# A hybrid encoder step on one core: reordered queues, earlier first units, and two heads in one instruction

## The chip, the core and the metric

The kernel runs on one core of a Trainium2 chip. Each of the core's engines (TensorE for matrix products, VectorE, ScalarE, GpSimd, and SyncE, which only issues transfers) works through its own list of instructions in order; what one needs from another it waits for with semaphores. The metric is the time of one execution on the device, in microseconds (us); less is better.

## The reference, cut to what matters

One layer of an encoder is computed for 16 meta tokens and 512 prompt frames together, and for 64 sampled frames over a cache of 528 rows: 592 columns of width 1024, all in fp32.

```python
hn = rms_norm(h, g_attn);  aq, ak, av, bq, bk, bv = split(hn @ w_qkv)    # 3072 wide
aq, ak = partial_rope(aq), partial_rope(ak)
# 4 differential heads: softmax(q1 k1) - lam * softmax(q2 k2), times v
# 8 stick-breaking heads:
z = q @ k * HEAD_DIM ** -0.5
log_1m = where(mask, log_sigmoid(-z), 0)
after = cumsum(log_1m, reverse=True) - log_1m
a = where(mask, exp(log_sigmoid(z) + after), 0) @ v
h = h + concat(rms_norm(a_out), rms_norm(b_out)) @ w_o
# PEER: 8 heads, each the best 16 of 128 x 128 experts by two sets of sub-keys
pre = einsum('thkd,td->thk', u[expert], x);  act = gelu(pre) * gate
h = h + einsum('thk,thkd->td', act, v[expert]);  y = rms_norm(h, g_final)
```

The keys and values of all tokens are outputs too.

## The kernel before, in words

All products that need full precision are split: an operand is rounded to a high part (by ScalarE) and a remainder (by VectorE), and TensorE makes three products. `hi_part` and `lo_part` do this for one 1024 x 128 tile of weights; two slots hold split tiles, so the next tile is split while one is multiplied. SyncE (SP) issues most loads; GpSimd (POOL) issues the gathers and some stores, and copies small pieces.

The stages, in order of time:

- **Projection**, to 251 us. 24 weight tiles, in the order of `QKV_TILES`: for each differential head its q, k and v tile, then the tiles of the stick-breaking heads. A tile is 48 matmuls in two halves of 24 over 296 columns each; `take_half` (VectorE) moves a half out of PSUM and multiplies it by the row factor of the norm, which TensorE spreads over the partitions by ten matmuls in the middle of tile 2. `beside(i)` puts other work of TensorE behind matmul i of a tile: the turning of values (`turn_values`, whose tail needs a `vs_t` copy of GpSimd), the scores of a differential head (`a_scores`, from tile 5 on), its transposes and values, the means of a norm. The rope of a head takes twelve transfers on SP, three instructions of VectorE (`rope`) and four transfers back; GpSimd then copies the sampled keys and stores the keys. What VectorE does at tile u is written out by hand: the remainder of tile u + 1, the maxima, `take_half(u, 0)`, the softmax of a differential head, at every third tile the rope, `take_half(u, 1)`.
- **Stick-break**, to 346 us. 16 pairs of heads' units, j = 0 to 15; the k rows are cut in four kinds of unit of 336, 416, 400 and 512 columns. For a pair TensorE makes the logits (`b_logits`), ScalarE `Abs`, `Exp` and `Ln` (`b_units`), VectorE `softplus`, `log_high` and `log_low`, TensorE the sums (`b_sums`), ScalarE the exponential `prob`, TensorE the values (`b_values`). TensorE's order at step j is: logits of pair j (they wait for `prob` of pair j - 3, whose PSUM banks they take), sums of pair j - 2, values of pair j - 3. Each elementwise step is done for one head after the other. The first logits stand at matmul 42 of tile 22, and at matmuls 14 and 40 of tile 23; ScalarE does the first units behind its work for tile 22, VectorE's part comes after its work for tile 23.
- **Output product, query product and norms**, to 530 us, untouched by the change but for `nm_factor`.
- **Up stage**, to 1186 us. 128 tiles of experts: three products of 128x384 per chunk (L1118), `Gelu` on ScalarE. VectorE makes the routing beside it and reduces rows that GpSimd gathers (`gathered`, in the order of `OPS`, paced by `DOT_LINE`); up to tile 112 the gates are scattered by one-hot matmuls and stored. SP loads weights four tiles ahead, and from tile 114 on the first group of gates (`load_gates(0, piece)`, four pieces) and from tile 119 the first four tiles of `v` (`load_v`).
- **Down stage**, to 1766 us. 128 tiles of `v`, of which three in four are split (`SPLIT`) as the weights are: `product` (activations times gates), `p_high` and `p_low`, `v_high` and `v_low`, 18 matmuls; the fourth is a plain fp32 tile of 12 longer ones. Gathered rows go on beside it. The first parts stand after the loop over the up tiles:

```python
            product(0)
            product(1)
            product(2)
            p_low(0)
            v_low(0)
            p_low(1)
```

## Time and profile before

| | |
|---|---|
| time of three runs, us | 1781.24 median, 1778.58 to 1785.48 |
| the profiled execution, us | 1781.97; span of its instructions 1780.2 |
| busy: TensorE, VectorE, ScalarE, GpSimd | 1709.8 (96%), 1377.7 (77%), 760.6 (43%), 640.2 (36%) |
| moved by DMA | 482.15 MB, mean 271 GB/s |

The span is from the first to the last instruction of the profiled execution, the rest of its time lies around it. A busy share is an average over all stages. In the rows below a time is in us from the span's start, followed by the length; `x` counts instructions that were joined into one row; in brackets stands how long the engine had been idle and what ended that. PEclk is the granted clock of TensorE: 1.00 is 2.4 GHz and 0.50 is 1.2 GHz.

### The profile page before, as it was taken

How to read it: one execution, taken by the hardware profiler on the slowest of the kernel's cores; microseconds unless marked ns; L12 is line 12 of the kernel's file. 1: busy time of each engine (PE TensorE's matmuls, PEld its weight loads, DVE VectorE, ACT ScalarE, POOL GpSimd, SP SyncE). 2: the span in 40 equal slices, each digit the busy share in tenths (PEclk: the TensorE clock that was granted, in tenths of full speed). 3: DMA queues.
4: the chain of work that ended last, by engine and by line, in shares of the span. 5: the costliest groups of instructions: out<-in, count | busy, mean ns of one | idle time of the engine just before them, and what ended most of it. 6: DMA issues, size and time to landing. Idle time of an engine off the chain costs nothing.

```text
span 1780.2 us, 26215 instructions
## 1 busy us (share of the span) xinstructions
PE 1709.8 (96%) x9663; PEld 1480.4 (83%) x9663; DVE 1377.7 (77%) x2584; ACT 760.6 (43%) x1522; POOL 640.2 (36%) x416
## 2 busy tenths in 40 slices
PE   6999999999999999999999999989999999999996
PEld 6888887799998999999999999876767676677664
DVE  4455434556788889999999998678778878787788
ACT  4234446634444334336788877332222222222222
POOL 1000000000001445553222555555566666656572
PEclk9999988999999999999999999999999999999998
DMA  7323210222225999998888999999999999999995
GB/s 247 106 79 105 61 50 1 68 84 65 82 83 172 360 358 356 355 353 288 280 284 299 339 363 370 392 358 378 375 400 382 394 390 391 404 401 389 401 369 205
DMA packets 157694, 482.15 MB, mean 271 GB/s; under 512 B 15984, under 2 KB 54896, under 8 KB 154496
## 3 DMA queue, kind: packets, MB, share of 16 engines
q1 hardware_dynamic: 100528, 272.51, 42.0%
q0 software_dynamic: 57040, 207.98, 31.7%
q8 instruction: 77, 1.26, 0.3%
q14 instruction: 49, 0.40, 0.1%
HBM read 421.59 MB, written 56.75 MB: 269 GB/s over the span
## 4 chain that ended last, share of the span: by engine, by line
PE 76%; DVE 13%; DMA 6%; ACT 2%; issue 1%; SPq 1%; POOL 0%; ACTq 0%; DVEq 0%; POOLq 0%
PE ps L1140 21%; PE ps L1118 18%; PE ps L697 10%; PE ps L1149 8%; PE ps L1055 6%; PE ps L1106 4%; PE ps L859 3%; DVE w_lo L1521 3%; DVE ring L1931 3%; DMA raw<-w_tiles 2%; DMA ring<-u_rows,idx_b 2%; DVE hot L1912 1%; DMA g_in<-gates_scattered 1%; DMA v_buf<-v_rows 1%; PE ps L856 1%
## 5 line engine op out<-in xcount | busy, mean ns | idle before, releaser
L1118 PE MATMUL ps<-md_hi,w_hi 128*128 128x384 f32 x1024 | 356.6, 348 | 20.8 <-DVE w_lo L1521 20.6
L1118 PE MATMUL ps<-md_hi,w_lo 128*128 128x384 f32 x1024 | 344.5, 336 | 0.0
L1118 PE MATMUL ps<-md_lo,w_hi 128*128 128x384 f32 x1024 | 344.4, 336 | 0.0
L677 POOL DMA_INDIRECT ring<-u_rows,idx_a x128 | 198.6, 1552 | 363.6 <-DVE dots L1931 251.6
L677 POOL DMA_INDIRECT ring<-v_rows,idx_a x128 | 223.8, 1748 | 139.0 <-DVE acc L1941 108.3
L1521 DVE TENSOR_TENSOR w_lo<-raw,w_hi 128x1024 fp32r<-128x1024 f32 x176 | 215.3, 1223 | 61.8 <-ACT w_hi L1447 38.8
L1931 DVE CUSTOM_DVE_ANT_0 ring<-ring,x_n 128x1024 f32<-128x1024 f32 x192 | 229.9, 1222 | 9.9 <-DMA ring<-u_rows,idx_b 8.1
L1941 DVE SCALAR_TENSOR_TENSOR acc<-ring,actg,acc 128x1024 f32<-128x1024 f32 x188 | 234.7, 1282 | 0.0
L1118 PEld LDWEIGHTS ps<-md_hi,w_hi 128*128 128x128 f32 x1024 | 193.3, 189 | 28.3 <-DVE w_lo L1521 27.5
L1140 PE MATMUL ps<-w_hi,p_hi 128*128 128x512 f32 x576 | 193.3, 417 | 8.8 <-DVE w_lo L1999 8.5
L1118 PEld LDWEIGHTS ps<-md_lo,w_hi 128*128 128x128 f32 x1024 | 193.5, 189 | 0.0
L1118 PEld LDWEIGHTS ps<-md_hi,w_lo 128*128 128x128 f32 x1024 | 193.1, 189 | 0.0
L1490 ACT CAST w_hi<-v_buf 128x1024 fp32r<-128x1024 f32 x96 | 100.4, 1046 | 199.0 <-PE ps L1140 193.6
L1999 DVE TENSOR_TENSOR w_lo<-v_buf,w_hi 128x1024 fp32r<-128x1024 f32 x96 | 117.4, 1223 | 86.5 <-ACT w_hi L1490 86.4
L1140 PE MATMUL ps<-w_hi,p_lo 128*128 128x512 f32 x576 | 181.9, 397 | 0.0
L1140 PE MATMUL ps<-w_lo,p_hi 128*128 128x512 f32 x576 | 180.5, 395 | 0.0
L1149 PE MATMUL ps<-v_buf,act_in 128*128 128x512 f32 x360 | 159.4, 592 | 0.5 <-DMA v_buf<-v_rows 0.5
L1140 PEld LDWEIGHTS ps<-w_hi,p_hi 128*128 128x128 f32 x576 | 108.0, 189 | 50.0 <-issue 26.8
L1479 ACT CAST p_hi<-act_in 128x384 fp32r<-128x384 f32 x90 | 46.2, 513 | 216.2 <-DVE act_in L1981 216.2
L1447 ACT CAST w_hi<-raw 128x1024 fp32r<-128x1024 f32 x127 | 132.3, 1042 | 13.7 <-DMA raw<-w_tiles 13.4
L1466 ACT ACTIVATE act_st<-ps 128x384 f32<-128x384 f32 x112 | 55.2, 493 | 185.2 <-PE ps L1118 185.0
L677 POOL DMA_INDIRECT ring<-v_rows,idx_b x64 | 109.4, 1709 | 68.0 <-DVE acc L1941 41.3
(275 smaller groups left out, 3313.8 us busy)
## 6 DMA issues: line engine op xcount, KB each, us to landing
raw<-w_tiles SPq DMA_DIRECT2D x176, 512.0 KB, 5.8
v_buf<-v_rows SPq DMA_DIRECT2D x128, 512.0 KB, 10.8
gates_scattered<-g_st SPq DMA_DIRECT2D x24, 1024.0 KB, 6.6
g_in<-gates_scattered SPq DMA_DIRECT2D x32, 768.0 KB, 14.8
activated<-act_st SPq DMA_DIRECT2D x112, 192.0 KB, 4.5
act_in<-activated SPq DMA_DIRECT2D x28, 768.0 KB, 12.1
xh<-x_t SPq DMA_DIRECT2D x16, 296.0 KB, 4.4
kv_t<-qkv SPq DMA_DIRECT2D x12, 296.0 KB, 4.4
```

The costliest lines, as they stand in the source:

```text
L677: pool.indirect_dma_start(ring[slot][:], None, u_rows if table == "u" else v_rows, bass.IndirectOffsetOnAxis(ap=idx, axis=0)).then_inc(gat ...
L697: mm = nc.tensor.matmul(ps[:, bank + h, 0:width], w[:, slot, kc, :], x[:, kc, c0:c0 + width], start=(m == 0), stop=(m == 23))
L1055: mm = nc.tensor.matmul(ps[:, 2 * slot + h, 0:HQ], w[:, slot, kc, :], x[:, kc, h * HQ:(h + 1) * HQ], start=(kc == 0 and j == 0), stop=(kc ...
L1118: mm = nc.tensor.matmul(ps[:, slot, 0:ND], w[:, slot, kc, :], x[:, kc, :], start=(kc == 0 and j == 0), stop=(kc == KC - 1 and j == 2))
L1140: mm = nc.tensor.matmul(ps[:, 2 + 2 * t + h, :], p[:, q % 3, t * P:(t + 1) * P], v[q % 2][:, 512 * h:512 * h + 512], start=(i == 0 and n = ...
L1149: mm = nc.tensor.matmul(ps[:, 2 + 2 * t + h, :], acts(i)[:, t * P:(t + 1) * P], v_buf[i % V_SLOTS][:, 512 * h:512 * h + 512], start=False, ...
L1447: nc.scalar.copy(w_hi[:, n % 2], raw_u[k]).then_inc(hi_ready, 1)
L1490: nc.scalar.copy(v_hi[q % 2], v_buf[i % V_SLOTS][:]).then_inc(v_hi_ready, 1)
L1521: TT(w_lo[:, slot], raw[:, slot] if src is None else src, w_hi[:, slot].bitcast(F32), SUB).then_inc(w_split, 1)
L1931: nc.vector.tensor_tensor_reduce(rows, rows, x_n[:, blk], 1.0, 0.0, MULT, ADD, dots[:, blk, k:k + 1]).then_inc(gath_used, 1)
L1941: nc.vector.scalar_tensor_tensor(dst, rows, by, dst, MULT, ADD).then_inc(gath_used, 1)
L1999: TT(v_lo[q % 2], v_buf[i % V_SLOTS][:], v_hi[q % 2].bitcast(F32), SUB).then_inc(v_ready, 1)
```

## The change

It has these parts:

- The second rounding of weights (tile 2) and its remainder stand ahead of the root of the norm.
- `take_half(u, 1)` stands ahead of the rope. GpSimd copies the sampled values of a head before it waits for that head's rope, and copies and stores its keys after (`SAMPLED` tells in which order copies count).
- The logits of pairs 0, 1 and 2 stand at matmul 4 of tile 22 and at matmuls 4 and 34 of tile 23; the wait for the means of the last differential head moves to the start of tile 23. ScalarE's units of pair 0 stand ahead of the last mean's logarithm, and VectorE's three steps of pair 0 (`first_units`) ahead of `take_half(23, 0)`. Their results go to a buffer of their own, `log_first`, in place of stored keys, so VectorE first waits for the key stores.
- `Abs`, `Exp`, `Ln`, `prob`, `softplus`, `log_high` and `log_low` each take both heads of a pair in one instruction (one per piece of a unit), over two PSUM banks where they read PSUM. Semaphores count pairs.
- `nm_factor` of a stick-breaking norm stands behind the units of its step.
- The first group of gates comes in eight pieces at tiles 114 to 121, the first `v` tiles at 120 to 123.
- `product(0)` and `product(1)` are made at up tile 126, and `p_high`, `v_high`, `p_low` and `v_low` of down tile 0 and the p parts of tile 1 at up tile 127. `v_high(0)` waits for up tile 126 alone.

```diff
-SAMPLED = [w for w in QKV_TILES if w // 4 in (1, 2, 4, 5)]
+SAMPLED = [8, 4, 9, 5, 10, 6, 11, 7] + [w for w in QKV_TILES if w // 4 in (4, 5)]
...
+G_FIRST = 8
...
+        log_first = [at(f"log_first{k}", [P, 2, U_COLS[0]], F32R, region + 5 * T * 4 + 8 * U_COLS[0] * k) for k in range(2)]
...
-        t_abs = [at(f"t_abs{k}", [P, 512], F32, xh_off + 2048 * k) for k in range(4)]
+        t_abs = at("t_abs", [P, 4, 512], F32, xh_off)
...
+        def logs_of(part, u, h):
+            if u == 0 and h < 2:
+                return log_first[part]
+            return (log_hi, log_lo)[part][u][:, (h // 2) % LOG_BUFS[u]]
...
             def load_gates(grp, piece):
-                buf, b0 = grp % 2, piece * (N_GB // 4)
+                per = N_GB // (G_FIRST if grp == 0 else 4)
+                buf, b0 = grp % 2, piece * per
...
-                if G_END + 2 <= i < G_END + 6:
+                if G_END + 2 <= i < G_END + 2 + G_FIRST:
                     load_gates(0, i - G_END - 2)
-                if G_END + 7 <= i < G_END + 11:
-                    load_v(i - G_END - 7)
+                if G_END + 8 <= i < G_END + 12:
+                    load_v(i - G_END - 8)
...
-                if w // 4 == 1:
-                    pool.wait_ge(rot_back, 64 * c + 64)
-                    nc.gpsimd.tensor_copy(k_cache[:, c, KP:T], qkv[:, w, KP:T]).then_inc(samples_copied, 1)
-                    pool.dma_start(kv_out[0][:, c, :], qkv[:, w, :]).then_inc(ak_stored, 16)
-                elif w // 4 in (2, 5):
+                if w // 4 in (2, 5):
                     nc.gpsimd.tensor_copy(vs_t[:, c + w // 20 * 4, N_META:80], qkv[:, w, KP:T]).then_inc(samples_copied, 1)
...
+                if w // 4 == 2:
+                    pool.wait_ge(rot_back, 64 * c + 64)
+                    nc.gpsimd.tensor_copy(k_cache[:, c, KP:T], qkv[:, 4 + c, KP:T]).then_inc(samples_copied, 1)
+                    pool.dma_start(kv_out[0][:, c, :], qkv[:, 4 + c, :]).then_inc(ak_stored, 16)
...
                     if n == N_QKV - 1:
                         pe.wait_ge(a_out, NA)
+                        pe.wait_ge(nm_ln, 2 * AH)
...
-                    if i == 42 and n == N_QKV - 2:
+                    if i == 4 and n == N_QKV - 2:
...
-                        pe.wait_ge(nm_ln, 2 * AH)
+                        b_logits(0)
+                    if i == 4 and n == N_QKV - 1:
                         pe.wait_ge(vt_taken, 16)
-                        b_logits(0)
-                    if i == 14 and n == N_QKV - 1:
                         b_logits(2)
-                    if i == 40 and n == N_QKV - 1:
+                    if i == 34 and n == N_QKV - 1:
...
+            hi_part(2, 0, 2)
             act.wait_ge(n1["sum"], 1)
...
+                k, b = 2 * j % 4, bank_of(2 * j)
+                act.wait_ge(b_z, 2 * j + 2)
+                if j >= 2:
+                    act.wait_ge(b_lo, 2 * j - 2)
+                for rows, o, n in UNITS[j % 4]:
+                    e = nc.scalar.activation(t_abs[0:rows, k:k + 2, o:o + n], ps[0:rows, b:b + 2, o:o + n], ACT.Abs)
+                e.then_inc(b_abs, 1)
+                act.wait_ge(b_abs, j + 1)
+                for rows, o, n in UNITS[j % 4]:
+                    t = t_abs[0:rows, k:k + 2, o:o + n]
+                    e = nc.scalar.activation(t, t, ACT.Exp, scale=-1.0)
+                e.then_inc(b_exp, 1)
...
+                    first = 2 * (j - B_LAG)
+                    k, b = first % PROBS, bank_of(first)
+                    act.wait_ge(b_cum, first + 2)
+                    if first >= PROBS:
+                        act.wait_ge(b_av, first - PROBS + 2)
+                    for rows, o, n in UNITS[b_at(first)[1]]:
+                        e = nc.scalar.activation(prob[0:rows, k:k + 2, o:o + n], ps[0:rows, b:b + 2, o:o + n], ACT.Exp)
+                    e.then_inc(b_prob, 2)
...
+                if i == N_EXP - 1:
+                    p_high(0)
+                    v_high(0)
+                    p_high(1)
                 act.wait_ge(u_done, i + 1)
...
+            lo_part(2, 0)
             dve.wait_ge(n1["std"], 2)
...
-            lo_part(2, 0)
...
+            def softplus(j):
+                k, b = 2 * j % 4, bank_of(2 * j)
+                dve.wait_ge(b_ln, j + 1)
+                for rows, o, n in UNITS[j % 4]:
+                    t = t_abs[0:rows, k:k + 2, o:o + n]
+                    last = nc.vector.scalar_tensor_tensor(t, ps[0:rows, b:b + 2, o:o + n], 0.0, t, ALU.max, ADD)
+                last.then_inc(b_soft, 1)
...
+            def first_units():
+                dve.wait_ge(ak_stored, 16 * AH)
+                for part in (softplus, log_high, log_low):
+                    part(0)
...
+                if u == N_QKV - 1:
+                    first_units()
                 take_half(u, 0)
...
+                take_half(u, 1)
                 if u % 3 == 0 and 0 < u <= 3 * AH:
                     if u == 3:
                         dve.wait_ge(tables_in, 16)
                     rope(u // 3 - 1)
-                take_half(u, 1)
...
+                if i == N_EXP - 2:
+                    product(0)
+                    product(1)
+                if i == N_EXP - 1:
+                    p_low(0)
+                    v_low(0)
+                    p_low(1)
...
-            product(0)
-            product(1)
             product(2)
-            p_low(0)
-            v_low(0)
-            p_low(1)
```

`log_high`, `log_low`, `b_sums` and `nm_factor` change in the same manner.

## Rows read from the trace of the kernel before

**Rows 1.** Timeline of TensorE, projection and stick-break: start, length, instruction, idle time before.

```profile
31.13 0.40 PE L697 MATMUL ps<-m_hi,w_hi 128*128 128x296 f32 x1 [2.49 <-DVE w_lo L1521]
...
52.92 0.40 PE L697 MATMUL ps<-m_hi,w_hi 128*128 128x296 f32 x1 [2.13 <-DVE qkv L1630]
...
58.05 0.28 PE L740 MATMUL ps<-cst,qkv 128*80 128x128 f32 x1 [2.29 <-POOL vs_t L654]
...
61.39 0.85 PE L770 MATMUL ps<-qkv 64*128 64x144 f32 x4
...
254.76 1.06 PE L859 MATMUL ps<-log_hi,ones_r 80*128 80x256 f32 x4 [3.28 <-DVE log_lo L1694]
...
260.79 2.08 PE L856 MATMUL ps<-qkv 64*128 64x512 f32 x4 [0.69 <-ACT prob L1328]
...
287.28 1.08 PE L928 MATMUL ps<-prob,v_nat 128*64 128x512 f32 x4
...
340.67 0.80 PE L859 MATMUL ps<-log_hi,ones_r 80*128 80x16 f32 x4 [2.27 <-DVE log_lo L1694]
```

**Rows 2.** Timeline of TensorE, end of the up stage.

```profile
1148.04 0.46 PE L1118 MATMUL ps<-md_hi,w_hi 128*128 128x384 f32 x1 [4.26 <-DVE w_lo L1521]
...
1191.93 1.19 PE L1140 MATMUL ps<-w_hi,p_hi 128*128 128x512 f32 x2 [5.47 <-DVE w_lo L1999]
```

**Rows 3.** Timelines of ScalarE, VectorE, SP and GpSimd, 24 to 57 us.

```profile
24.25 0.70 ACT L1174 ACTIVATE nsq<-xh 128x592 f32<-128x592 f32 x1 [0.84 <-DVE sq_sum L1529]
...
28.77 1.99 ACT L1161 CAST w_hi<-raw 128x1024 fp32r<-128x1024 f32 x2
...
40.68 1.05 ACT L1161 CAST w_hi<-raw 128x1024 fp32r<-128x1024 f32 x1 [9.12 <-PE ps L697]
...
47.20 1.05 ACT L1161 CAST w_hi<-raw 128x1024 fp32r<-128x1024 f32 x1 [4.88 <-PE ps L697]
...
37.29 0.78 DVE L1567 COPY factor<-ps 128x592 f32<-128x592 f32 x1 [6.21 <-PE ps L710]
...
50.23 0.77 DVE L1637 TENSOR_TENSOR r_own<-r_own,tab 64x592 f32<-64x592 f32 x1 [5.55 <-DMA r_rot<-qkv]
...
40.84 0.64 SPq L510 DMA_DIRECT2D r_own<-qkv  x1
...
56.58 0.23 POOL L651 COPY k_cache<-qkv 128x64 f32<-128x64 f32 x1 [30.59 <-DMA qkv<-r_own]
```

**Rows 4.** Timelines of ScalarE and VectorE, last pair of the stick-break stage.

```profile
334.81 0.68 ACT L1256 ACTIVATE qkv<-qkv 128x576 f32<-128x576 f32 x1
...
335.39 1.08 ACT L1272 ACTIVATE t_abs<-ps 128x512 f32<-128x512 f32 x2
...
338.05 1.29 DVE L1672 SCALAR_TENSOR_TENSOR t_abs<-ps,t_abs 128x512 f32<-128x512 f32 x2 [2.88 <-ACT t_abs L1284]
```

**Rows 5.** Windows: stretch, length, busy time and instructions per engine, PEclk, DMA share, GB/s.

```profile
32.20:35.60 3.40, 3.40 (x15) 3.40 (x15) 0.00 (x0) 0.00 (x0) 0.00 (x0) 0.50 0.47 145
...
254.76:277.86 23.10, 22.41 (x125) 19.05 (x125) 9.88 (x21) 10.49 (x27) 0.00 (x0) 0.50 0.00 1
...
284.45:297.57 13.12, 13.12 (x130) 10.56 (x129) 8.38 (x19) 10.60 (x26) 0.00 (x0) 1.00 0.00 1
```

**Rows 6.** Windows: end of the up stage, down stage.

```profile
1115.00:1175.00 60.00, 53.99 (x299) 52.85 (x298) 41.32 (x58) 18.69 (x26) 31.27 (x24) 0.97 1.03 396
...
1175.00:1190.00 15.00, 10.78 (x61) 10.14 (x59) 13.14 (x22) 3.65 (x7) 9.29 (x7) 0.98 0.77 256
...
1195.00:1740.00 545.00, 541.71 (x2018) 379.48 (x2017) 439.36 (x518) 136.54 (x184) 337.10 (x196) 1.00 1.02 389
```

**Rows 7.** Groups by form, ScalarE, stick-break stage: shapes, count, busy us, mean ns.

```profile
L1272 ACT ACTIVATE t_abs<-ps 128x512 f32<-128x512 f32 x8 | 4.3, 596 | 0.0
```

**Rows 8.** Chain that ended last, down stage: start, length, what.

```profile
1191.93 14.70 PE ps L1140 x54
...
1211.78 12.56 PE ps L1140 x54
```

More of the change, by code:

```diff
@@ L883, in logs @@
                 def logs(lg, v, rows, o, n):
-                    return lg[v][0:rows, (h // 2) % LOG_BUFS[v], h % 2, o:o + n]
+                    return logs_of(lg, v, h)[0:rows, h % 2, o:o + n]
                 if u == 0:
-                    for lg in (log_hi, log_lo):
+                    for lg in range(2):
                         for k2 in range(4, 0, -1):
@@ L896, in b_sums @@
                     for _, kt, o, n in GROUPS[u]:
-                        for lg in (log_hi, log_lo):
+                        for lg in range(2):
                             for k2 in range(4, kt, -1):
@@ L1345, in _ @@
                 for c in range(AH, KC - 1):
+                    if c < KC - 2 and j == 4 * (c - AH) + 11:
+                        nm_factor(c)
                     if j == 4 * (c - AH) + 7:
@@ L1715, in _ @@
                 for part in (softplus, log_high, log_low):
-                    for idx in (2 * j, 2 * j + 1):
-                        part(idx)
+                    if j >= 1:
+                        part(j)
             nm_scaled(AH + 1)
```

179 lines of the change are left out of this document (72 added, 107 removed).

## The prediction

> **What bounds the kernel now.** I read the page first: TensorE is busy for 96% of the span, VectorE 77%, ScalarE 43%, so time can go only where TensorE waits or runs at its lower clock. Next I read TensorE's timeline for its idle time. Of the 70 us in which it idles, the change can reach these waits: before projection tile 2, in the middle of tile 4 and in its tail, at the start and the end of the stick-break stage [rows 1], and at the end of the up stage (the 128 expert tiles of L1118) [rows 2]. Then I read the other engines' timelines beside each wait [rows 3, 4], to see what was late, and last the windows, for the granted clock and the DMA load [rows 5, 6]. The lower clock matters as much as the waits: after the 3.28 us wait at 251.48 TensorE runs at 0.50 until 277.9, though it hardly idles [rows 1, 5]. In the down stage (from 1191.9) it is busy for 541.7 of 545 us while the DMA engines move 389 GB/s at a share of 1.02 [rows 6]: two bounds close together.
>
> **The start of the projection.** ScalarE rounds tile 2's weights (`hi_part`) at 28.77, behind the root that waits for the sum of squares; the last square ends at 24.95 [rows 3]. Put there, the rounding ends at 26.0, VectorE's remainder (1.23 us, the length of `w_lo`) at 27.25, and tile 1 ends at 28.64, where the 2.49 us wait began. So this wait goes, and with it the half clock that follows it from 32.2 [rows 5]. Delayed by it are the square, the root and the reciprocal by nothing: they wait for TensorE's sum until 27.05, past 27.25 less the hand-over.
>
> Tile 2 then runs from 28.65. A tile takes 6.52 us (40.68 to 47.20, both released by TensorE); tile 2 took 9.55, of which I put 1.7 to the clock and 1.3 to the ten spread matmuls in its middle [rows 3]. The factor copy, at 37.29 before, comes at 28.65 + 3.26 + 1.3 = 33.2, 4.1 us sooner. Everything up to the first rope hangs on it in a row: two `take_half`, tile 3's remainder, tile 1's two `take_half`, then twelve transfers from 40.84 on SP, the rope at 50.23, and four transfers back, landed when GpSimd copies at 56.58 [rows 3]. Shifted by 4.1 they land at about 52.4.
>
> The wait inside tile 4 (2.13 us, for `take_half` queued behind the rope) goes, as `take_half` now stands ahead of it. Its tail waited 2.29 us for GpSimd's `vs_t` copy, queued behind the wait for the rope's return; with the copy first it needs only an eviction of tile 2. What is late next is the rope itself: the first scores need its return. TensorE would reach them at 28.65 + 7.8 (tile 2 with its spread) + 6.5 + 7.4 (tile 4 with its transposes, an estimate) + 1.4 (ten matmuls of tile 5) = 51.8, so they start at 52.4 instead of 61.39 [rows 1]: **9.0 us**. At worst another 1 us goes to the queue (SP's load of tile 6 stands behind the four transfers), at best the rope is no limit and it is 9.6. The later three ropes move by some 3 us to after `take_half`; their weights and scores have most of a tile (6.5 us and more) in hand, so I cost them at nothing.
>
> **The start of the stick-break stage.** Logits of pair 0 move from matmul 42 to matmul 4 of tile 22, ScalarE's units ahead of the last mean, and VectorE's three steps ahead of the first `take_half` of tile 23. By the lengths that the same steps have now (0.9 to 1.3 us each [rows 4]) I estimate that ScalarE then ends near 238 and VectorE, after the remainder of tile 24's weights, at some 247.5, 4 us before tile 23 does; only a delay over that would show. The sums, which waited until 254.76, can follow tile 23 at 251.48. Queued behind VectorE's new steps is only `take_half` of tile 23, whose result is needed after the tile. The new wait for the stored keys was met long before.
>
> From 251.48 to 277.86 TensorE did 26.4 us; its work from 254.76 is the first three pairs, and the same sequence at the upper clock takes 13.12 us, of which 1.0 is a block of values (L928, 287.28 to 288.29) that the first pass does not have [rows 1, 5]. One wait stays: logits of pair 3 need the exponentials of pair 0, 0.69 before; as one instruction over two heads they start after both sums, about 0.95. With 0.3 for two more such waits the stretch is 12.1 + 0.95 + 0.3 = 13.4, so **13.0 us** are gained. This needs the clock to stay up; if it falls as before, only the wait goes, and the gain is 2.
>
> **Pairs in one instruction.** One `Abs` of 512 columns takes 596 ns, two in a row 1.08 us, so the second costs 0.48: the engine already overlaps them [rows 4, 7]. As one instruction I estimate 1.02 to 1.08. But `Exp` must then wait for the whole `Abs`, and VectorE for both heads' `Ln`; so far it began after the first head's (338.05, while ScalarE still works) [rows 4]. In the steady part of the stage TensorE has no waits that would be saved, so nothing is gained; where the block of values (0.8 to 1.0 us) is shorter than the exponential of a pair (0.8 to 1.1 with hand-over), logits wait 0.15 to 0.4. I count three of 0.4 and two of 0.15: **1.5 us lost**, between 0 and 4.
>
> At the end nothing hides the chain. The exponentials end 0.35 later, the factor (0.68, at 334.81) no longer stands ahead of the last units, the three ScalarE steps cost 0.2 more, VectorE starts 0.5 later, and TensorE no longer starts on the first head alone, 0.6. The 2.27 us wait grows by **1.0** to 3.3 [rows 1, 4]. Of the waits shown all of 2.49 us and more were followed by half clock, and this one of 2.27 was not [rows 1, 2] (nor were some others of over 2 us in other stages); so I add **2.0** for the clock, between 0 and, as after 251.48, 12.
>
> The Trainium skill, VectorE: DVE Perf Modes, on the TRN2 errata, says that a fixed latency stands between instructions of VectorE and ScalarE, so that one large tile pays it once. By it the pairs would shorten the chain rather than lengthen it. The overlap speaks against that [rows 4, 7], and it is a rival below.
>
> **The end of the up stage.** TensorE waits for weights, 4.26 us at once and then less [rows 2]: it idles 6.0 of the 60 us from 1115 to 1175, and at a mean clock of 0.97 loses 1.8 more. The DMA engines are full there, 396 GB/s at a share of 1.03 [rows 6]. The gates now come in eight pieces of half the size and the `v` loads one tile later. The bytes ahead of the last weights stay, but for one `v` tile: 0.52 MB at 396 GB/s is 1.3 us. I take **1.5**; if the smoother order hides the stall it is 7.8, and if the last weights now meet the gates, -3.
>
> **The start of the down stage.** The 5.47 us wait is the chain product, high part, remainder, done after the last up tile. Now VectorE does it at tiles 126 and 127, beside TensorE's 4.2 us of tile 127. The wait falls to 0.2, and the first three split tiles, 14.70 us after the wait, need 12.56 [rows 2, 8]: 2.1 more. Next late is tile 1's remainder, queued behind VectorE's last three gathered rows and a product: I estimate 1.25. That makes **6.2 us**. Less time for loads before the stage costs 1.0: between 0, as the DMA engines moved only 256 GB/s from 1175 to 1190, and all 6, as behind that they have little in hand [rows 6].
>
> **Sum.** 9.0 + 13.0 - 1.5 - 1.0 - 2.0 + 1.5 + 6.2 - 1.0 = 24.2 us. The profiled execution took 1781.97 us, 1.8 more than its span, and 0.04% more than the median of the runs. So 1758 us.
>
> **Rivals.** (1) The clock still falls when the stick-break stage begins, at the 0.95 us wait for the exponentials. For it: TensorE stayed at 0.50 there for 23.9 us with hardly a wait. Against: from 277.9 on it held 1.00 through the same mix. It costs 11: 1769. (2) The stall for weights dissolves (7.8 instead of 1.5), or the pairs shorten the chain after all (the errata rule: no waits in the steady part, the last wait under 2.3 and no half clock, 4.5 back): 1752 to 1754. (3) The DMA engines take back what they are asked for sooner: both gains at the down stage vanish, 6.7: 1765. (4) Slower: the waits that the pairs add keep the clock at 0.50 through the stick-break stage. Each us at the lower level costs half a us. The other gains are about 14, so it decides from some 55 us at half clock (23.9 before); over the whole stage of some 90 us it gives 1790 or more. Against: after 277.9 there are waits on ScalarE's side, and no fall.
>
> **How the numbers follow.** Forecast 0.60 (its own range 1752 to 1766), rival 1 0.15, rival 2 0.13, rival 3 0.08, rival 4 0.04. From 1747 to 1771 only rival 4, the worse half of rival 1 and the best of rival 2 are left out, under 2 in 10. About 0.5%, 9 us, is what a measurement of this kernel can tell from no change. Faster by more means under 1773: all of the forecast and of rivals 2 and 3, most of rival 1, 0.91; within it 0.05, slower 0.04.
>
> **What would show it.** Right: no wait before tile 2 and in tile 4, the first scores near 52; sums directly behind tile 23 with a clock of 1.00 from 240 to 330; a wait of 3.3 us at the last pair; under 0.5 us between the last up tile and the first down tile. Wrong: half clock in the stick-break stage, waits of TensorE for `prob` or `log_lo` over 0.5 us in its steady part, weights still 6 us late at the end of the up stage, or longer waits on `g_in` and `v_buf` in the down stage.

## The result, and the profile after

| | before | after |
|---|---|---|
| median of 13 runs, us | 1782.3 (1778.58 to 1788.06) | 1770.61 (1765.24 to 1780.06) |
| the profiled execution, us | 1781.97, span 1780.2 | 1768.51, span 1766.7 |
| busy: TensorE, VectorE, ScalarE, GpSimd, us | 1709.8, 1377.7, 760.6, 640.2 | 1703.0, 1376.4, 756.7, 638.1 |

The ratio is 0.9936, 95% interval 0.9922 to 0.9949; the same kernel in a second session of four runs gave 0.9909 (0.9892 to 0.9925), 1766.47 us, 16.3 under the kernel before. So it is faster, at the upper edge of the range, but the gain of the medians, 11.7 us, is less than half of the 24.2 forecast. Three of the 13 runs stand apart at 1778 to 1780 us with a mean granted clock of 0.984 to 0.985, the other ten at 1765 to 1774 with 0.987 to 0.994; a likely reason, argued and not shown, stands in the account of the prediction.

The two profiled executions differ by 13.5 us. Stage by stage, each from the start times of TensorE's instructions:

| stretch | before, us | after, us | gained | forecast |
|---|---|---|---|---|
| start to the first scores | 61.39 | 52.26 | 9.1 | 9.0 |
| start to tile 7 (holds the line above) | 78.19 | 73.57 | 4.6 | 9.0 |
| end of tile 23 to the logits of pair 5 | 26.38 | 13.33 | 13.1 | 13.0 |
| from there to the output product | 68.87 | 73.43 | -4.6 | -4.5 |
| output product to up tile 112 | 761.60 | 764.02 | -2.4 | 0 |
| up tile 112 to the first down tile | 83.60 | 81.31 | 2.3 | 6.7 in all |
| first down tile to the end | 588.25 | 587.69 | 0.6 | |

The stick-break stage (third and fourth row) is as forecast to a tenth of a us. Three places are not: the way to tile 7, the stretch behind the output product, and all that follows tile 112. The timeline of TensorE after, projection:

```profile
52.26 0.97 PE L778 MATMUL ps<-qkv 64*128 64x144 f32 x8 [0.68 <-DMA qkv<-r_own]
...
59.27 0.37 PE L705 MATMUL ps<-m_hi,w_hi 128*128 128x296 f32 x1 [0.82 <-DVE qkv L1639]
...
62.49 0.33 PE L801 MATMUL ps<-cst,p_a 128*128 128x128 f32 x1 [2.43 <-DVE p_a L1616]
```

The waits before tile 2, in tile 4 and in its tail [rows 1] are gone, and the scores follow the rope's return at 52.26. But in tile 6 two waits are new, for VectorE's `take_half` and for the weighted probabilities `p_a`. Where they come from stands in the timelines of SP, ScalarE and VectorE after:

```profile
48.22 2.43 SPq L524 DMA_DIRECT2D qkv<-r_own  x4
50.69 0.58 SPq L495 DMA_DIRECT2D raw<-w_tiles  x1
...
55.00 1.05 ACT L1169 CAST w_hi<-raw 128x1024 fp32r<-128x1024 f32 x1 [5.32 <-DMA raw<-w_tiles]
...
56.08 1.23 DVE L1528 TENSOR_TENSOR w_lo<-raw,w_hi 128x1024 fp32r<-128x1024 f32 x1 [5.62 <-ACT w_hi L1169]
...
57.67 1.09 DVE L1599 TENSOR_REDUCE stat<-ps 128x2 f32<-128x288 f32 x2
...
61.65 0.78 DVE L1616 SCALAR_TENSOR_TENSOR p_a<-p_a,stat 128x144 f32<-128x144 f32 x2
```

Read it from the top: SP issues the load of tile 6 behind the rope's four return transfers; ScalarE idles 5.32 us for it, VectorE 5.62 us for ScalarE, and the maxima stand behind that remainder though the scores were done at 53.2. The kernel before had the same order, but its scores came only at 61.39, when the load had landed.

The timeline of TensorE after, stick-break stage:

```profile
246.77 0.54 PE L867 MATMUL ps<-log_first,ones_r 80*128 80x256 f32 x4
...
250.56 1.13 PE L864 MATMUL ps<-qkv 64*128 64x512 f32 x4 [0.96 <-ACT prob L1335]
...
320.39 0.61 PE L867 MATMUL ps<-log_hi,ones_r 80*128 80x16 f32 x3 [0.89 <-DVE log_lo L1675]
...
326.07 0.80 PE L867 MATMUL ps<-log_hi,ones_r 80*128 80x16 f32 x4 [2.43 <-DVE log_lo L1675]
```

The sums follow tile 23 with no wait (3.28 us in [rows 1]), the wait for the exponentials is 0.96 us where 0.95 was forecast, and the wait at the last pairs is 0.89 + 2.43 = 3.32 where 3.3 was. Three more waits for `prob` of 0.34 us and four of 0.12 to 0.17 stand between. The windows after (columns as in [rows 5]):

```profile
246.77:260.26 13.49, 12.24 (x126) 10.32 (x124) 9.11 (x11) 9.14 (x13) 0.00 (x0) 1.00 0.01 1
63.93:67.34 3.41, 3.41 (x13) 1.99 (x12) 1.17 (x3) 0.11 (x2) 0.10 (x1) 0.50 0.17 33
1097.71:1179.02 81.31, 73.22 (x402) 71.94 (x401) 56.68 (x81) 25.41 (x36) 39.24 (x29) 0.94 0.96 365
1168.00:1182.00 14.00, 13.70 (x61) 13.16 (x62) 12.53 (x22) 4.92 (x8) 4.29 (x3) 0.81 0.48 158
...
1097.71:1610.61 512.90, 499.78 (x1986) 369.50 (x1985) 404.37 (x496) 134.34 (x183) 307.02 (x188) 0.99 1.01 388
326.75:330.16 3.41, 3.41 (x14) 3.12 (x13) 0.00 (x0) 0.00 (x0) 0.00 (x0) 0.50 0.89 294
```

First row: the start of the stick-break stage at clock 1.00, where the kernel before had 0.50 [rows 5]. Second and last: the new waits in tile 6 and at the last pairs are each followed by half clock. Third to fifth are the seam, where the up stage ends and the down stage begins, and what follows it. From tile 112 to the first down tile TensorE has no wait at the first down tile, as forecast, but stands still before up tiles 121 and 126:

```profile
1139.46 0.69 PE L1126 MATMUL ps<-md_hi,w_hi 128*128 128x384 f32 x1 [2.31 <-DVE w_lo L1528]
...
1168.30 0.69 PE L1126 MATMUL ps<-md_hi,w_hi 128*128 128x384 f32 x1 [5.27 <-DVE w_lo L1528]
```

And the fifth row, tile 112 to down tile 96, has a twin in the kernel before, in these windows:

```profile
1108.33:1621.68 513.35, 498.93 (x1986) 368.81 (x1985) 404.50 (x497) 134.50 (x184) 307.85 (x188) 0.99 1.01 388
1177.00:1191.00 14.00, 8.78 (x50) 8.28 (x48) 12.46 (x21) 4.65 (x9) 9.76 (x7) 0.94 0.76 246
```

The same work took 513.35 us before and 512.90 after, at a DMA share of 1.01 and 388 GB/s in both, though a 5.5 us wait was taken away. At the seam itself, 14 us wide, the DMA engines moved 246 GB/s before and 158 after.

### The profile page after: what moved, and what is told of

It is laid out like the page before. It is cut to its first block, busy times and chain, and to the rows that moved or that the text cites. A ratio compares the mean times of both kernels' runs of the same rounds, so it can differ in the third digit from the quotient of the medians.

```text
span 1766.7 us, 26050 instructions
## 1 busy us (share of the span) xinstructions
PE 1703.0 (96%) x9663; PEld 1475.5 (84%) x9663; DVE 1376.4 (78%) x2524; ACT 756.7 (43%) x1442; POOL 638.1 (36%) x416
## 4 chain that ended last, share of the span: by engine, by line
PE 74%; DVE 15%; DMA 7%; ACT 2%; issue 2%; SPq 1%; ACTq 0%; DVEq 0%
PE ps L1148 20%; PE ps L1126 18%; PE ps L705 10%; PE ps L1157 8%; PE ps L1063 6%; PE ps L1114 4%; DVE w_lo L1528 3%; DVE ring L1945 3%; DMA raw<-w_tiles 3%; DMA g_in<-gates_scattered 2%; PE ps L867 2%; DVE hot L1926 1%; DMA v_buf<-v_rows 1%; PE ps L864 1%; PE ps L778 1%
## 5 line engine op out<-in xcount | busy, mean ns | idle before, releaser
L685 POOL DMA_INDIRECT ring<-v_rows,idx_a x128 | 219.7, 1717 | 140.7 <-DVE acc L1955 108.7
L1994 DVE TENSOR_TENSOR w_lo<-v_buf,w_hi 128x1024 fp32r<-128x1024 f32 x96 | 117.0, 1218 | 75.6 <-ACT w_hi L1462 75.5
## 6 DMA issues: line engine op xcount, KB each, us to landing
g_in<-gates_scattered SPq DMA_DIRECT2D x28, 768.0 KB, 16.3
act_in<-activated SPq DMA_DIRECT2D x28, 768.0 KB, 13.1
```

What stands on the lines that cost most here:

```text
L685: pool.indirect_dma_start(ring[slot][:], None, u_rows if table == "u" else v_rows, bass.IndirectOffsetOnAxis(ap=idx, axis=0)).then_inc(gat ...
L1994: TT(v_lo[q % 2], v_buf[i % V_SLOTS][:], v_hi[q % 2].bitcast(F32), SUB).then_inc(v_ready, 1)
```

## The experiments

All times are medians in us; each ratio is to runs of the kernel before on the same chip. Behind the first result, four sessions gave the runs: after_again, load_early, down_late and v_late; units_late, heads_all, le_vl and le_vl_gs; gates_old, gates_half, gates_sooner and best; gates_from2, gates_from2_down_late, best2 and best2_last. Times of one session can be set side by side, others by their ratios. "Tile 7" is the start of projection tile 7, "stick-break" is from the start of tile 23 to the output product, "tail" from up tile 112 to the end of the span; these columns are of one profiled execution each.

| kernel | time | ratio (95%) | tile 7 | stick-break | 112 to down | tail |
|---|---|---|---|---|---|---|
| before | 1782.3 to 1784.3 | 1 | 78.2 | 104.8 | 83.6 | 671.9 |
| changed kernel | 1770.6 | 0.9936 (0.9922 to 0.9949) | 73.6 | 96.3 | 81.3 | 669.0 |
| after_again | 1766.5 | 0.9909 (0.9892 to 0.9925) | 74.3 | 96.3 | 78.6 | 668.6 |
| load_early | 1767.2 | 0.9916 (0.9893 to 0.9938) | 68.3 | 94.7 | 81.0 | 676.1 |
| units_late | 1782.7 | 1.0001 (0.9984 to 1.0017) | 73.0 | 108.1 | 79.5 | 671.6 |
| heads_all | 1765.4 | 0.9900 (0.9877 to 0.9923) | 73.8 | 92.0 | 80.1 | 671.2 |
| down_late | 1772.6 | 0.9944 (0.9924 to 0.9964) | 74.2 | 104.7 | 84.6 | 672.1 |
| v_late | 1764.2 | 0.9891 (0.9874 to 0.9908) | 74.8 | 96.3 | 74.6 | 665.4 |
| gates_old | 1768.2 | 0.9922 (0.9897 to 0.9947) | 74.6 | 96.3 | 78.0 | 668.3 |
| gates_half | 1767.4 | 0.9910 (0.9876 to 0.9943) | 71.5 | 97.4 | 78.3 | 661.3 |
| gates_sooner | 1767.2 | 0.9893 (0.9872 to 0.9913) | 74.8 | 96.3 | 81.6 | 670.7 |
| gates_from2 | 1764.9 | 0.9903 (0.9883 to 0.9922) | 73.3 | 96.3 | 79.9 | 667.9 |
| gates_from2_down_late | 1766.5 | 0.9905 (0.9885 to 0.9925) | 73.6 | 101.8 | 84.5 | 667.4 |
| le_vl | 1757.9 | 0.9852 (0.9829 to 0.9874) | 68.9 | 97.8 | 75.5 | 671.4 |
| le_vl_gs | 1759.5 | 0.9869 (0.9850 to 0.9889) | 68.2 | 104.7 | 74.1 | 663.2 |
| best | 1752.4 | 0.9814 (0.9794 to 0.9834) | 67.9 | 93.5 | 76.4 | 662.3 |
| best2 | 1749.8 | 0.9823 (0.9807 to 0.9839) | 68.0 | 90.4 | 75.6 | 662.8 |
| best2_last | 1755.3 | 0.9846 (0.9828 to 0.9865) | 67.9 | 101.1 | 75.2 | 661.4 |

**The changed kernel again (after_again).**

> The changed kernel once more, to see which of its waits and clock falls are its own. Theory A (what was lost against the forecast is lost by the order of the queues): the waits before the softmax values in tile 6 (2.4 us), and before the last up tiles (5.3 and 2.3 us) come again within 1 us, with half clock behind the first. Rival (chance of one execution): the waits at the end of the up stage move by over 2 us, the first down tile starts over 2 us earlier or later against tile 112. The half-clock stretches at 559 and 808 us follow waits that are the same in both kernels; if they come and go between executions, they are no effect of the change.

The waits in tile 6 came again (0.91 and 2.44 us). At the end of the up stage the same transfers gave other waits, 0.9, 3.7 and 1.2 us at most in place of 2.3 and 5.3, and the first down tile came 2.7 us sooner after tile 112; yet the tail was 668.6 against 669.0. So that much of the seam is chance, and in these two executions it did not reach the end. From the output product to tile 112 it took 761.6 us, as before the change: the half clock behind a wait near 559 us was not there, that at 808 lasted 3.41 us and not 6.83. The 2.4 us lost there are chance too.

**The load of tile 6 (load_early).**

```diff
@@ move_out, ahead of the return of a rope
+                    if h == 0:
+                        load_tile(6)
                     sp.wait_ge(rope_done, h + 1)
@@ SP, projection
             for n in range(1, N_QKV + 2):
-                load_tile(n)
+                if n != 6:
+                    load_tile(n)
```

> SP issues the load of weight tile 6 ahead of the wait for the first rope instead of behind its four return transfers. Theory A: the load was late, VectorE's remainder of tile 6 stood in line for it and the maxima of the first head behind that; now the remainder is done before the first scores end (53.2), the maxima follow at 53.5, the weighted probabilities are ready near 59.5, the waits of 0.82 and 2.43 us shrink to under 0.6 together, no half clock follows, and tile 7 starts near 69.4 instead of 73.6: 4 us faster than the changed kernel, about 1767. Rival B (the chain maxima, exponentials, sums is simply too long for scores that come 9 us sooner): the 2.4 us wait stays above 1.5 us and tile 7 starts after 72.5.

Timelines of SP, ScalarE, VectorE and TensorE of this kernel:

```profile
44.45 0.44 SPq L495 DMA_DIRECT2D raw<-w_tiles  x1
...
50.01 1.05 ACT L1172 CAST w_hi<-raw 128x1024 fp32r<-128x1024 f32 x1 [0.37 <-PE ps L708]
...
53.61 1.09 DVE L1602 TENSOR_REDUCE stat<-ps 128x2 f32<-128x288 f32 x2
...
58.76 0.49 PE L804 MATMUL ps<-cst,p_a 128*128 128x128 f32 x3
```

The maxima come 4.1 us sooner, TensorE takes `p_a` at 58.76 without a wait, no half clock follows, and tile 7 starts 5.3 us sooner (9.9 us ahead of the kernel before): theory A. Up to tile 112 this kernel is 9.3 us ahead of the changed one (1.6 of the rest is half clock that did not follow the last pair, 2.4 the chance between the output product and tile 112). At the end it is 2.2 ahead, with a tail of 676.1: the stages behind tile 112 took 7 us back. Which transfer or wait did that is not shown. Nor do the runs show the 4 us: 1767.2 us against 1766.5 for the changed kernel in the same session.

**The early units (units_late).** The three logits, ScalarE's units and VectorE's `first_units` are put back:

```diff
-                    if i == 4 and n == N_QKV - 2:
+                    if i == 42 and n == N_QKV - 2:
...
-                    if i == 4 and n == N_QKV - 1:
+                    if i == 14 and n == N_QKV - 1:
...
-                    if i == 34 and n == N_QKV - 1:
+                    if i == 40 and n == N_QKV - 1:
...
-                if u == N_QKV - 1:
-                    first_units()
...
             nm_low(AH - 1)
+            first_units()
```

> The logits of pairs 0, 1 and 2 stand at matmul 42 of tile 22 and 14 and 40 of tile 23 again, ScalarE's units of pair 0 behind its work for tile 22 and VectorE's behind its work for tile 23; the pairs stay one instruction. From the start of projection tile 23 to the start of the output product the changed kernel took 96.3 us, the kernel before 104.8. Theory A (it was the early units that took the 3.3 us wait and the half clock behind it away): the wait before the first sums returns with 3 to 4.5 us, half clock behind it for 17 to 24 us; the stretch takes 106 to 110 us. Rival B (the clock falls there by chance, whatever the wait): only the wait returns, 99 to 100 us. Rival C (one instruction for two heads did it): 96 to 97 us.

The timeline of TensorE:

```profile
250.01 1.06 PE L867 MATMUL ps<-log_first,ones_r 80*128 80x256 f32 x4 [3.62 <-DVE log_first L1675]
```

The wait is back, half clock follows for 23.9 us, the stage takes 11.9 us more: theory A, and the ratio is 1.000. All that the change gains without its early units is spent elsewhere in it.

**Two heads in one instruction (heads_all).** Each step loops over the heads again, for instance:

```diff
-                for rows, o, n in UNITS[j % 4]:
-                    e = nc.scalar.activation(t_abs[0:rows, k:k + 2, o:o + n], ps[0:rows, b:b + 2, o:o + n], ACT.Abs)
-                e.then_inc(b_abs, 1)
+                for idx, m in heads_of(j):              # (2j, 1), (2j + 1, 1)
+                    k, b = idx % 4, bank_of(idx)
+                    for rows, o, n in UNITS[j % 4]:
+                        e = nc.scalar.activation(t_abs[0:rows, k:k + m, o:o + n], ps[0:rows, b:b + m, o:o + n], ACT.Abs)
+                    e.then_inc(b_abs, m)
```

> Each elementwise step of the stick-break stage is done for one head after the other again, in two instructions, with the early first units and the order of the factor kept. Theory A (one instruction lets the next engine start later): the waits for prob of 0.34 us in the steady part and the 0.89 us wait at the last pairs go, the wait for prob at 249.6 falls from 0.96 to 0.7, the last wait falls from 2.43 to about 2 and no half clock follows it; the stretch from tile 23 to the output product falls from 96.3 to 92 to 94 us. Rival B (the Trainium skill, VectorE: DVE Perf Modes, TRN2 errata: one large tile pays a fixed latency once): VectorE and ScalarE fall behind with two instructions, the last wait grows above 3 us, 97 us or more. Rival C (hidden either way): within 0.7 us of 96.3.

TensorE at the last pair:

```profile
321.99 0.94 PE L870 MATMUL ps<-log_hi,ones_r 80*128 80x16 f32 x4 [1.70 <-DVE log_lo L1685]
```

One wait of 1.70 us in place of 0.89 and 2.43, 0.69 in place of 0.96 at the start, none of the others: 4.3 us less, theory A but for the half clock behind the last wait, which stayed (3.4 us). The joined instructions do save engine time (ScalarE 760.6 to 756.7 us), but not on the path. The errata rule of the Trainium skill (VectorE: DVE Perf Modes, the TRN2 errata), by which one large tile read from SBUF pays a fixed latency once, fits the engine's time; it says nothing of what the next engine waits for, and that decided here. The 4.3 us are of one profiled execution: the ratio, 0.9900, does not stand clear of the changed kernel's 0.9909 and 0.9936.

**The early first down parts (down_late).** `product`, `p_high`, `v_high` and the low parts stand behind the up loop, as before the change.

> The products, high and low parts of the first down tiles stand behind the loop over the up tiles again, as in the kernel before; the rest is the changed kernel. Theory A (the early parts took away the 5.5 us wait and the half clock behind it): a wait of 5 to 6 us before the first down tile returns, and the first four down tiles take 2 us more at half clock; end 6 to 8 us later than the changed kernel. Rival B (the down stage is bound by its transfers, which take back what it gains at its start): the end is within 2 us of the changed kernel's.

A wait before the first down tile is back, 3.8 us. From tile 112 to that tile it took 3.3 to 6 us more than the changed kernel, the down stage 0 to 2.5 less, and the tail is 3.1 to 3.5 us longer: between the theories, half of the forecast's 6.2. The median is 6.1 us behind that of the changed kernel in the same session, 1766.5. Not all of this is the seam's: in the profiled execution the clock also fell at the start of the stick-break stage, in instructions that are the changed kernel's own, and of the twelve timed ones four have its mean clock, 0.984 or 0.985; the median of the other eight, 1770.3, is 3.8 behind. The window at that place:

```profile
251.30:268.37 17.07, 17.07 (x102) 13.92 (x103) 6.91 (x8) 8.66 (x12) 0.00 (x0) 0.50 0.00 1
```

**The first v tiles (v_late).**

```diff
-                if G_END + 8 <= i < G_END + 12:
-                    load_v(i - G_END - 8)
+                if G_END + 11 <= i < G_END + 15:
+                    load_v(i - G_END - 11)
```

> The first four tiles of v are loaded at up tiles 123 to 126 instead of 120 to 123, behind the last weights. Theory A (the transfers of one queue are served in order, so every v tile ahead of the weights delays them): three v tiles, 1.57 MB at 396 GB/s, are 4.0 us; the wait of 5.3 us before tile 126 falls to 1 to 2 us, tile 112 to the first down tile takes 76 to 78 us instead of 81.3, the down stage starts without a wait as before, 3 to 5 us faster. Rival B (GpSimd's gathers, half of the bytes, fill whatever place the v tiles leave): under 1.5 us gained. Rival C (the first v tiles are then late themselves): the 4 us come back as a wait at the first down tiles.

```profile
1168.00:1182.00 14.00, 12.92 (x65) 11.23 (x64) 13.71 (x23) 5.33 (x9) 7.35 (x6) 1.00 0.92 330
...
1098.98:1607.83 508.85, 499.04 (x1985) 366.50 (x1985) 404.57 (x496) 134.67 (x183) 298.30 (x188) 1.00 1.02 391
```

The windows of this kernel: the largest wait in the up stage's end is 1.14 us, and the first down tile comes 74.6 us after tile 112, better than theory A. Of these 4 to 6.7 us the tail keeps 3.2 to 3.6 (in the runs 1764.2 us against 1766.5 in the same session), and what it keeps fits the first row: at the seam the DMA engines move 330 GB/s and not 158, and 321 in the poorest 14 us there. Over 14 us the difference is 2.4 MB, or 6 us of transfers at 390 GB/s; in the changed kernel the last weights and the first four v tiles had landed at 1172.1, and v tiles 4 and on wait for the last up tile, at 1179.

**The gates (gates_old, gates_half, gates_sooner).**

```diff
@@ gates_old (with v tiles at 119 to 122)
-G_FIRST = 8
+G_FIRST = 4
@@ gates_half
-                if i % 16 in (0, 3, 6, 9) and i < N_EXP - 16:
+                if i % 16 in ((0, 3, 6, 9) if i // 16 % 2 == 0 else (0, 3)) and i < N_EXP - 16:
@@ gates_sooner
-                if i % 16 in (0, 3, 6, 9) and i < N_EXP - 16:
-                    load_gates(i // 16 + 1, i % 16 // 3)
+                if i % 16 in (0, 2, 4, 6) and i < N_EXP - 16:
+                    load_gates(i // 16 + 1, i % 16 // 2)
```

> The changed kernel with the first group of gates in four pieces at tiles 114 to 117 and v tiles at 119 to 122, as in the kernel before. From up tile 112 to the first down tile the changed kernel took 81.3 us, 78.6 when repeated (78.6 to 81 in five kernels with this part). Theory A (in a full queue the sizes of the pieces do not matter, and one v tile more ahead of the last weights costs 1.3 us): 80 to 82.5 us, the end within 2 us of the changed kernel. Rival B (the forecast's upper bound: the smoother order saved up to 7.8 us): 84 us or more. Rival C (the smaller pieces made the last weights later): under 78 us.

78.0 and 668.3: nothing that the change's own scatter (78.6 to 81.3, 668.6 to 669.0) does not hold. Neither the eight pieces nor the later v tile gained or cost a us that shows.

> The changed kernel, with half of the gates of groups 2, 4 and 6 not loaded (6 transfers of 768 KB, 4.7 MB of 252 MB, some 12 us at 390 GB/s; the products of those tiles then use old gates in their second half). Theory A (after tile 112 TensorE's floor of 17.7 us for four down tiles is reached wherever the transfers leave it): the waits at the end of the groups concerned go, the other groups keep theirs; the down stage takes 570 to 572 us instead of 574 to 576. Rival B (the transfers bind all along, so time falls with the bytes): 12 us less, down to TensorE's floor of 566 to 568.

From the first down tile to the end of the last it took 569.3 us, nearly all of it at TensorE's own 17.7 us for four tiles (its floor): with 4.7 MB less, TensorE is the bound, and the tail is 7.3 to 7.7 us shorter. So the transfers were the bound, up to where TensorE's floor begins; whether by their bytes or by gates that come late, this run alone does not tell. The median says little of it: two of the four executions took 1758.7 and 1761.4 us, two 1773.4 and 1773.6.

> The changed kernel with the pieces of the later groups of gates issued at tiles 0, 2, 4, 6 of a group of 16. From up tile 112 to the end of the span seven kernels so far took 665 to 676 us (the changed kernel 669, 668.6 when repeated). Theory A (gates that land just too late in a full DMA queue take back what the seam of the stages gained): VectorE no longer waits for gates (27 us before), 662 to 666 us. Rival B (only the bytes count): 667 to 670 us, other waits in their place.

In the changed kernel VectorE waits in the down stage:

```profile
DVE act_in L1976 <- DMA g_in<-gates_scattered: 26.6, 7, 6.8
```

(us in total, times, the longest). With the gates sooner these waits are gone, but one v tile of the first group came late. TensorE's timeline at that place, and a window of all that follows:

```profile
1235.69 4.51 PE L1157 MATMUL ps<-v_buf,act_in 128*128 128x512 f32 x6 [4.88 <-DMA v_buf<-v_rows]
```

```profile
1259.89:1755.92 496.03, 496.03 (x1850) 347.81 (x1848) 407.03 (x460) 126.40 (x168) 284.93 (x175) 1.00 1.00 386
```

With its half clock that wait cost 6.9 us (by the end of that v tile, against gates_from2 below); the tail is 670.7, so nothing is left of what the gates gave. The bytes stayed, and one late transfer took the place of seven.

**The gates of groups 2 to 7 alone, with and without the early parts (gates_from2, gates_from2_down_late).**

> The changed kernel with gates of groups 2 to 7 issued at tiles 0, 2, 4, 6 of a group, those of group 1 at 0, 3, 6, 9 as before. Theory A (late gates were the bound of the down stage, not the bytes): no wait for gates from tile 32 on, the 4.9 us wait for a v tile that all sooner pieces gave does not come, the down stage takes 567 to 570 us in place of 574 to 576, from tile 112 to the end 661 to 665. Rival B (bytes): 574 or more.

> The same with the first down tiles' parts behind the loop over the up tiles. Theory A (the seam's gain was real and was given back to the late gates): the 4 to 5 us wait and half clock return, and nothing gives them back: from tile 112 to the end 667 to 671 us, 5 to 7 us more than with the early parts. Rival B (the early parts only move the wait for the last weights): at most 3 us more.

Windows from tile 112 to the first down tile and from there to the last, first kernel:

```profile
1095.01:1174.91 79.90, 71.62 (x401) 69.80 (x401) 56.82 (x81) 25.33 (x36) 41.58 (x29) 0.98 0.97 372
1174.91:1749.19 574.28, 568.49 (x2113) 396.88 (x2112) 467.66 (x548) 146.80 (x196) 338.03 (x206) 1.00 1.00 383
```

Second kernel:

```profile
1103.47:1187.98 84.51, 73.39 (x401) 72.13 (x401) 59.81 (x87) 26.67 (x39) 44.24 (x33) 0.94 0.95 360
1187.98:1757.09 569.11, 568.51 (x2112) 398.73 (x2112) 464.35 (x542) 145.94 (x197) 335.18 (x203) 1.00 1.00 385
```

This speaks against theory A of both: with the gates in time the early parts bring the first down tile 4.6 us forward, and the down stage takes 5.2 us more. The tails are 667.9 and 667.4. Where the kernel without them runs at TensorE's floor, the one with them waits in the middle for v tiles (0.4 and 1.3 us) and for split tiles. So it was not the order of the gates that took the gain back. Both kernels move the same bytes, at 383 and 385 GB/s in the down stage, and in both the DMA engines move little at the seam, 177 and 180 GB/s in the poorest 14 us; so it is the transfers that are late. This rests on one profiled execution of each: the medians, 1764.9 and 1766.5, are not clear of noise.

**Put together (le_vl, le_vl_gs, best, best2, best2_last).** le_vl has the early load and the late v tiles; le_vl_gs the sooner gates as well; best also one instruction per head; best2 is best with the gates of group 1 as they were; best2_last is best2 with one instruction per head at the last pair only.

> Both: the load of weight tile 6 ahead of the rope, and the first v tiles at up tiles 123 to 126. Theory A (from up tile 112 on the time is that of some 252 MB at about 390 GB/s, 665 to 670 us in the profile whatever TensorE waits for at the seam of the two stages; what is gained ahead of tile 112 is kept): tile 112 starts at 1088 as with the early load alone, the span is 1753 to 1759 us. Rival B (something in the down stage ends at 1764 us whatever comes before, as three different kernels did): span 1763 to 1766. Rival C (the gain of either kernel adds up at the seam and is kept): the first down tile at 1163, the span 1752 or less.

The median, 1757.9, answers to theory A. The profiled execution does not: it was the slowest of its five (1753.4 to 1769.7), reached tile 112 at 1096.6 and not 1088, and has a tail of 671.4, though at its seam the poorest 14 us moved 313 GB/s. Nor is the tail the time of 252 MB at 390 GB/s, as expected: that is 646 us, and over the changed kernel's tail the mean is 377 GB/s.

> As the kernel with early load and late v tiles, and the four pieces of each later group of gates are issued at tiles 0, 2, 4 and 6 of a group of 16 in place of 0, 3, 6 and 9. In the down stage of the changed kernel VectorE waits seven times for gates, 27 us in all (35 with the early load), and TensorE's waits stand in the last four tiles of each group. Theory A (the gates come just too late, their order decides): VectorE waits under 12 us for gates, the blocks of four tiles at the end of each group take 17.7 to 18.0 us instead of 18.3 to 19.5, 4 to 8 us faster than without. Rival B (the DMA engines are full, so whatever comes sooner makes another transfer late): the waits move to v tiles or gathered rows, within 1.5 us.

VectorE waits no more for gates, and the down tiles take 575.4 us from the first to the last, in place of 582.2, in these two executions, but the medians, 1759.5 and 1757.9, do not tell them apart.

> All that the runs point to: the load of tile 6 ahead of the rope, v tiles at up tiles 123 to 126, later gates sooner, and one instruction per head in the stick-break stage, with the changed kernel's early first units. Expected from the parts: tile 23 starts at 232, the output product at 324 to 325 if the clock stays up (10 us more if it falls at the start of the stick-break stage), up tile 112 at 1085 to 1087, 662 to 664 us from there: a span of 1748 to 1751, 1750 us; ratio 0.982. Rival (the down stage takes it back as it did with the early load alone): 1757 or more.

> Early load of tile 6, v tiles at 123 to 126, gates of groups 2 to 7 sooner, one instruction per head. The v wait of 2.4 us and its half clock in block 2 of the down stage go: 1746 to 1750 us in the profiled execution, 3 us less than with all groups sooner. Rival: the wait moves to the gates of group 1 (block 3), no gain.

Both near their expectations, 1752.4 and 1749.8; the 2.4 us wait for a v tile gave way to one of 2.2 us for the gates of group 1, so best2's rival was right about the wait. best2's tail is no shorter than best's (662.8 against 662.3); the 3.3 us between the two profiles are 3.1 us of the stick-break stage, where no half clock followed the last wait this time. Against the changed kernel's two medians these versions are 14 to 21 us faster, against the kernel before 1.8%.

> As before, but only the last pair of the stick-break stage has one instruction per head. Theory A (forecast: 1.0 us of wait and 2.0 of clock at the end, 1.5 in the steady part): from tile 23 to the output product 94 us, against 92 with one instruction per head throughout and 96.3 with pairs. Rival B (the cost lies in the steady part): 95 us or more.

Undecided as to its question: the clock fell at the start of the stage, for 13.65 us (101.1 us in all). What the waits show is that the 0.96 and the three of 0.34 us stay and the one at the end is 1.13: the tail of the stage gained 2.2 us of waits, the steady part none.

One thing shows only across these kernels: with late v tiles and sooner gates together (le_vl_gs, best, best2, best2_last) the tails are 661.4 to 663.2 us, as short as that of gates_half, and all bytes are moved. Late v tiles alone gave 665.4 and 671.4, sooner gates alone 667.9 and 670.7. So the amount to be moved did not fix the changed kernel's 669 us; the order of the transfers, with both changes, is worth some 6 us of it. Each of these tails is of one profiled execution.

## Why the prediction was right in the middle and wrong at both ends

- **Start of the projection: the step "at worst another 1 us goes to the queue (SP's load of tile 6 stands behind the four transfers)".** The queue was seen and mis-sized. The waits went, the scores came at 52.26 (forecast 52.4), and then the load cost 0.82 + 2.43 us of waits and half clock behind them: 4.5 given back, not 1. I looked for the load's effect on the scores, where it has none; it acts on VectorE's remainder, which stands ahead of the maxima. Shown by load_early, where both waits and the half clock are gone and tile 7 comes 5.3 us sooner.
- **Start of the stick-break stage, 13.0.** Right: 13.1 in the trace, 11.9 when undone. But rival 1 is not excluded, it is a matter of the execution, and that the profiled one kept its clock is luck. Of 13 profiled kernels with the early units and with pairs, four (down_late, le_vl_gs, gates_from2_down_late, best2_last) show half clock there for 13.7 to 17.1 us, a stage of 101.1 to 104.7 us against 96.3; its chance of 0.15 was half of that share. The measured 1770.6 us lie near rival 1's 1769, but for other reasons: the profiled execution is at 1768.5 without that fall. That the three runs of 1778 to 1780 us are such executions is argued from their clock, not shown.
- **Pairs, -1.5, -1.0 and -2.0.** Right, in sum and in its parts: -4.6 in the trace, of which the new waits in the steady part are 1.6, the growth at the last pairs 1.05 and half of 3.41 us at half clock 1.7; 4.3 came back when it was undone. The errata half of rival 2 falls.
- **End of the up stage, +1.5.** The eight pieces and the later v tile did nothing that can be told from chance (gates_old). The sign named for wrong came: weights were late, by 2.31 and 5.27 us before tiles 121 and 126. With the v tiles behind the last weights no wait there is over 1.14 (v_late), so more was to be had from the v loads than the one tile, 1.3 us, that the prediction priced.
- **Start of the down stage, +6.2 less 1.0: "Less time for loads before the stage costs 1.0: between 0 [...] and all 6".** This is the second step that failed: the wait went as forecast, but all that follows tile 112 gained 2.9 us and not 6.7. I counted the 5.5 us as TensorE's. TensorE and the transfers were both at their limit, as the first paragraph of the prediction says of the down stage, and the sum of a stage with two limits cannot be made from one engine's waits. Rival 3, given 0.08, came true for 3.8 of its 6.7 us. Of the 5.2 us that the early parts were to bring, down_late shows 3.1 to 3.5 kept, gates_from2 with and without them none: 4.6 us sooner, 5.2 us longer. That the transfers take the rest is read from their rates, and how much they take differs between the two pairs.
- **What the prediction had no term for:** 2.4 us between the output product and tile 112, from half clock behind waits that did not change (764.0 us in this execution; 761.6 in five others, before the change among them, and up to 766.0 in the rest).

From 24.2: 4.4 less at tile 6, 2.4 less by chance, 3.8 less behind tile 112 are 13.6, the 13.5 of the two profiles.

## What to carry to other kernels

When work is moved forward, go through what the engines that serve it have queued ahead of the next step too, in their new times: a load that was hidden behind a late result is not hidden behind an early one. Where two limits lie close together, price a removed wait in the scarcer of the two: from tile 112 on that was the transfers, and what helped was their order, v tiles that fill the 14 us in which the DMA engines had little to do (v_late) and with them sooner gates, more than the wait. One instruction over two tiles saves time on its engine and delays the hand-over; here that engine was not the limit, and the hand-over cost 4.3 us.

## What the hardware showed that I had not expected

- The same instructions, with the same wait of 0.96 us, were followed by 13.7 to 17.1 us at half clock in four of 13 profiled executions and by none in nine. The three kernels with one instruction per head, whose wait there is 0.68 or 0.69 us, show no fall in their profiles, and their 14 timed executions stay within 4.8 us of each other for each kernel. That the shorter wait is the reason is not shown.
- The DMA engines moved 383 to 394 GB/s in the 513 us from up tile 112 on, in every kernel. The Trainium skill (DMA: Bandwidth & Descriptors, "Where 436 GB/s comes from") puts the limit of HBM for one core near 358 GB/s, as half of what a stack gives to two cores. This program ran on one core, and the windows above are over that figure, so for it the measurement decides.
- The waits at the end of the up stage moved by up to 3 us between two executions of one kernel (after and after_again), while their tails stayed within 0.5 us of each other.
